# Transposing only the rows that an expert block has

## The edit

The transposition reads `rows` partitions of the gathered tile, takes the top left `rows` x `rows` corner of the identity, and writes `rows` columns of each 128-column slot in PSUM. Its number of rows is that of the coming block, so the loop hands that on, and the last two main blocks get a loop of their own, since the block behind them has 128 rows.

```diff
             if first % 2:
-                body(first, first % 2)
+                body(first, first % 2, capacity(first), capacity(first + 1))
                 first += 1
-            ends = [b for b, rows in CAPACITY if b > first] + [MAIN_BLOCKS]
+            ends = [b for b, rows in CAPACITY if b > first] + [MAIN_BLOCKS - 2, MAIN_BLOCKS]
             for start, end in zip([first] + ends[:-1], ends):
                 with eng.Fori(0, (end - start) // 2) as i:
                     for j in range(2):
-                        body(2 * i + (start + j), (start + j) % 2, capacity(start))
+                        body(2 * i + (start + j), (start + j) % 2, capacity(start),
+                             P if j and end == MAIN_BLOCKS else capacity(start))
...
-            def transpose_rows(b, s):
+            def transpose_rows(b, s, rows=P):
                 pe.wait_ge(xg_loaded[s], b * 8 + (16 - 8 * s))
                 for half in range(2):
                     ge(pe, xgT_copied, 2 * b + (half - 1))
                     for k in range(KT // 2):
                         c0 = (half * KT // 2 + k) * P
-                        last = pe.transpose(bank[half][:, k * P:(k + 1) * P], xg[:, s, c0:c0 + P], ident[:, :])
+                        last = pe.transpose(bank[half][:, k * P:k * P + rows], xg[0:rows, s, c0:c0 + P],
+                                            ident[0:rows, 0:rows])
                     last.then_inc(xgT_ready, 1)
...
-            def expert_step(b, s, rows=P):
+            def expert_step(b, s, rows=P, coming=P):
                 first_up(b, s, rows)
                 second_up(b, s, rows)
-                transpose_rows(b + 1, 1 - s)
+                transpose_rows(b + 1, 1 - s, coming)
                 down(b - 1, 1 - s)
```

More of the change, by code:

```diff
@@ L585, in _, with load_expert @@
             used = sp.value_load(blocks_over[0:1, 0:1], min_val=0, max_val=MAX_OVER) + MAIN_BLOCKS
-            def load_expert(b, s, rows=P):
+            def load_expert(b, s, rows=P, coming=P):
                 first = isinstance(b, int) and b < 2
@@ L977, in copy_xgT, with expert_block @@
                                    ACT.Copy).then_inc(xgT_copied, 1)
-            def expert_block(b, s, rows=P):
+            def expert_block(b, s, rows=P, coming=P):
                 act.wait_ge(h1_ready, b + 1)
```

## The computation

```python
def expert_block(args):
    toks, e = args
    xb = x_pad[toks]
    h = jax.nn.silu(xb @ w1[e]) * (xb @ w3[e])
    return h @ w2[e]
```

## Where the time went without the edit

| | us |
|---|---|
| median of three runs | 1643.78 |
| the profiled execution's own time | 1642.99 |
| its span | 1641.4 |
| PE busy | 1534.3 |
| PEld (weight loads, overlapping PE) busy | 990.1 |
| one block of 104 rows, start to start | 19.46 |
| one block of 112 rows, start to start | 20.31 |

### Profiler output for the unedited kernel

One profiled execution on the slowest core, in us unless ns is written; L12 is line 12 of the kernel. 1 busy time (PEld: TensorE's weight loads), 2 busy tenths in 40 slices (PEclk: granted clock), 3 DMA queues, 4 the chain that ended last, 5 costly groups with the idle time before them and its releaser, 6 DMA issues.

```text
span 1641.4 us, 33544 instructions
## 1 busy us (share of the span) xinstructions
PE 1534.3 (93%) x14244; PEld 990.1 (60%) x14244; DVE 518.4 (32%) x1082; ACT 396.1 (24%) x578; POOL 168.9 (10%) x234
## 2 busy tenths in 40 slices
PE   8999999999989998999883999999999999999990
PEld 3444446545545554555442887777777777777860
DVE  3850044535525445434458001111111111111114
ACT  4120044455345434313440100000000000000004
POOL 2010000000000000000102011111111111111110
PEclk9999999999999999999995999999999999999995
DMA  6131132132132314434673899999999999999958
GB/s 225 39 128 65 64 135 79 64 130 84 58 118 71 123 58 162 156 138 177 229 259 128 335 315 345 355 352 355 356 357 343 373 363 364 363 367 360 383 177 319
DMA packets 76482, 364.04 MB, mean 222 GB/s; under 512 B 9816, under 2 KB 22616, under 8 KB 63216
## 3 DMA queue, kind: packets, MB, share of 16 engines
q1 hardware_dynamic: 57488, 300.90, 49.4%
q0 software_dynamic: 18336, 60.41, 12.3%
q10 hardware_dynamic: 576, 1.59, 0.3%
HBM read 299.06 MB, written 63.80 MB: 221 GB/s over the span
## 4 chain that ended last, share of the span: by engine, by line
PE 52%; DMA 3%; DVE 3%; ACT 2%; issue 1%; DVEq 0%; SPq 0%; POOLq 0%; ACTq 0%
PE bank L1801 24%; PE bank L1819 13%; PE bank L1646 7%; DMA wup<-w 2%; PE bank L1708 2%; PE bank L1791 2%; ACT junk L995 1%; PE bank L1720 1%; PE bank L1592 0%; PE bank L1726 0%; DVE wide L1275 0%; DMA x_dram<-mid,sidx 0%; PE bank L1601 0%; DMA mid<-mix_dram 0%; DMA wup<-x_dram 0%
## 5 line engine op out<-in xcount | busy, mean ns | idle before, releaser
L1801 PEld LDWEIGHTS bank<-xgT,wup 128*64 128x64 f32 (+1 forms) x7936 | 418.3, 142 | 27.9 <-issue 21.2
L1801 PE MATMUL bank<-xgT,wup 128*64 128x104 f32 (+2 forms) x7936 | 424.7, 258 | 3.8 <-issue 1.7
L1500 PE MATMUL bank<-wide,mid 128*128 128x512 f32 x960 | 423.8, 597 | 3.7 <-issue 3.7
L1500 PEld LDWEIGHTS bank<-wide,mid 128*128 128x128 f32 x960 | 180.6, 191 | 218.1 <-issue 217.2
L1819 PE MATMUL bank<-wide,hidT 128*128 128x512 f32 x544 | 239.2, 593 | 1.0 <-DVE mid L1446 1.0
L1819 PEld LDWEIGHTS bank<-wide,hidT 128*128 128x128 f32 x544 | 100.9, 191 | 115.5 <-issue 113.7
L1436 DVE TENSOR_TENSOR hidT<-sil,bank 128x512 f32<-128x512 f32 x34 | 23.4, 688 | 395.3 <-PE bank L1801 368.2
L1646 PE MATMUL bank<-early,mid 128*128 128x512 f32 x288 | 127.4, 597 | 0.0
L982 ACT ACTIVATE sil<-bank 128x512 f32<-128x512 f32 x34 | 20.3, 597 | 415.8 <-PE bank L1801 415.8
L1446 DVE TENSOR_SCALAR mid<-bank,gate_of 128x512 f32<-128x512 f32 x68 | 51.0, 751 | 205.2 <-PE bank L1819 205.1
L764 POOL DMA_INDIRECT x_dram<-mid,sidx x34 | 53.2, 1565 | 583.8 <-DVE gidx L1429 501.3
(11 more groups left out here) (225 smaller groups left out, 1254.5 us busy)
## 6 DMA issues: line engine op xcount, KB each, us to landing
wup<-w SPq DMA_DIRECT2D x68, 2048.0 KB, 17.7
wide<-w SPq DMA_DIRECT2D x34, 2048.0 KB, 10.3
u_dram<-ustage POOLq DMA_DIRECT2D x60, 256.0 KB, 2.3
rin<-u_dram SPq DMA_DIRECT2D x60, 256.0 KB, 4.3
mid<-w_in SPq DMA_DIRECT2D x23, 512.0 KB, 3.6
wide<-x_t SPq DMA_DIRECT2D x12, 512.0 KB, 11.3
mix_dram<-mixst POOLq DMA_DIRECT2D x24, 256.0 KB, 2.5
mid<-x_all SPq DMA_DIRECT2D x12, 512.0 KB, 5.4
```

The lines of the kernel that those rows point to most:

```text
L1500: last = pe.matmul(PROJ[u % 3][:, :], wsec[:, slot, k, :], nT[:, k, g * GT:(g + 1) * GT], start=(k == 0), stop=(k == KT - 1))
L1801: last = pe.matmul(bank[out_bank][c0:c0 + wide_tile, f * P:f * P + rows], weights[:, s, k, f * P + c0:f * P + c0 + wide_tile], xgT[:, k, 0 ...
```

## Forecast, written ahead of the run

TensorE, never resting in the expert stage, was taken as the bound. With weight loads holding the transpositions' pace the saving summed to zero, leaving 1643 us, range 1638.5 to 1647.5.

## Timing with the edit

Change in run time: -0.16%.

Over 20 runs of each kernel the median went from 1643.62 us (1640.18 to 1647.54) to 1641.07 us (1638.05 to 1643.81). The ratio is 0.9984 with a 95% interval of 0.9977 to 0.9991: some 2.6 us faster, clear of noise and well inside half a per cent. The profiled execution's span went from 1641.4 to 1638.6 us.

What follows compares the result with a forecast made beforehand.

Steps and rivals of the forecast that it cites:

- sum by columns: Transpositions of the 28 smaller blocks: if moving columns set the pace, 13.6 or 20.4 ns saved each, 3.9 us at most.
- the load alone can hold the pace at 108 ns: Expert-stage transpositions: eight back-to-back weight loads fill 0.86 us, go by their unchanged 128 columns, so nothing is saved.
- The brake: 104-row blocks: full DMA engines, w1 with 0.3 us left; part of 2.4 us becomes waiting, some 2 us stay overall.
- The extra loop for the last two blocks: Last two main blocks: their own loop costs each engine one more loop entry, under 1 us.
- The strongest way to the other side: Smaller blocks: load overlap spoiled, or one DMA wait per block, 28 x 0.3 us = 8 us, 1653 us; slower 0.04.

## Afterwards

### Why the prediction was right or wrong

The prediction said: no change, 1643 us, range 1638.5 to 1647.5, since the weight loads hold the pace of the transpositions and so the sum is zero. The time, 1641.07 us, lies in the range and within half a per cent, but the argument for zero was wrong. The number held because the range was wide enough for the other answer too: 1643 us less the 3.9 us of the whole sum by columns is 1639.1, still inside it.

**The main cause of the outcome: a transposition gets shorter with the block's rows.** The eight of a block take 1.02 us at 128 rows, 0.92 at 112, 0.86 at 104, and 0.65 when cut to 72 rows: 0.83 ns per row and transposition, about two cycles at 2.4 GHz (the granted clock was 1.00 in this stretch). TensorE hardly rests in this stage (2.8 of 314 us in the 104-row blocks before the change), so it starts the next block that much sooner: from block 3 to block 32 the kernel lost 2.60 us in the trace, against 2.55 us between the medians. That the two agree so closely is partly luck, as the trace also has 0.48 us more ahead of block 3 and 0.7 us less behind block 32. The 0.7 us come from a shorter pause ahead of the last down product; whether the loop of its own for the last two blocks brought that is open.

**The step that failed: "the load alone can hold the pace at 108 ns".** It rested on the eight weight loads standing back to back for 0.86 us while the eight matmuls took 0.87 us. When two overlapping streams run at the same pace, the rows don't say which one leads. After the change the eight loads filled 0.74 us, with the same 128 columns each; with 96 columns loaded in place of 128 the eight transpositions took 0.85 us in place of 0.86. So the columns that are loaded do not hold the pace. The prediction cited "TensorE: Matmul & The Clock Gate" of the Trainium skill, section "LDWEIGHTS (loading the stationary operand)", for loads that go by columns, about P / 1.2 ns for P columns, an estimated 107 ns for 128. For ordinary float32 matmuls against the identity the runs agree: 111 ns from load to load, with 104 partitions or 128, and with 32 moving columns as with 104. For transpositions they don't: with the 0.15 us taken off that the eight take longer behind a product of 64-column loads (1.02 us against 0.87 behind 128-column ones), one takes (0.65 - 0.15) / 8 = 63 ns at 72 rows, with the same 128 columns to load. There the measurement decides; the rule was carried to a mode in which it does not hold the pace.

What is not told apart is which side of the square corner counts, the moving columns or the partitions that are loaded, since in this kernel's transposition they are one number. With ordinary matmuls in place of the transpositions, a block's loads took the same 1.86 us with 104 and with 128 partitions, which speaks for the moving columns, but that is the other mode. The price speaks for them too: the down product's 16 matmuls move 512 columns each, with loads of all 128 partitions, and take 6.87 us, which is 0.84 ns a column.

**The sum by columns was nearly right.** It was given as at most 3.9 us, 13.6 and 20.4 ns per transposition at 112 and 104 rows. A block's eight gave 0.10 and 0.16 us, but the step gained only 0.094 and 0.14, as the down product behind them grew by 0.01 and 0.02 us. Over 13 and 15 blocks that is 1.2 + 2.1 = 3.3 us.

**The brake was real, its size is not settled.** It was said that DMA engines at a share of 1.01 and w1 landing 0.3 us ahead of its use would turn part of the 104-row gain into waiting and leave some 2 us. TensorE's pauses between blocks 16 and 32 rose from 2.8 to 3.5 us, by one trace of each kernel, and 2.6 us stayed. With half of each w3 left out, all of these pauses vanished and the kernel took 1637.10 us. With all of w3 and transpositions of 72 rows, this stretch took 1.8 us longer than after the change, though TensorE had less to do. In the 112-row stretch w1 landed after a median 16.3 us before the change, with a step of 20.31 us, so there nothing was given back.

**The extra loop for the last two blocks** was priced under 1 us. On TensorE no step at its entry shows more than a 0.13 us pause, ahead of block 30's gate product. The strongest way to the other side did not come: no wait appeared in every block. It was put at 1653 us, though 8 us on top of 1643.78 make 1652.

### What to carry to other kernels

Two streams of one engine that run back to back at the same pace, here loads and matmuls, do not tell which one leads; look for a row where only one of them has another size before forecasting that a cut brings nothing. Where a stage has both TensorE and the DMA engines full, take the gain per step, subtract the slack of the transfer that is needed next, and count the steps: here 112-row blocks kept all of theirs and 104-row blocks about two thirds, by one trace of each kernel. Once the transfers bind, further cuts of TensorE's work buy waiting: with transpositions of 72 rows the 112-row blocks gained another 2.75 us and the 104-row blocks nothing.

### What the runs showed of the hardware

- A float32 transposition of 128x128 costs about half of the same product as an ordinary matmul: eight took 1.02 us with 128 rows, while eight ordinary ones took 1.98 us, as 16 instructions, though 104 partitions and 128 columns went in. The kernels with ordinary matmuls for the smaller blocks took 22 to 24 us more than the kernel before.
- Pauses that the profile lists as issue (0.92 and 0.52 us ahead of gate products) vanished together with those listed as waits for w1 when half of each w3 was left out: they too came from the weight traffic.
- The shorter the transpositions, the longer the down product that follows: 6.87 us behind 128 rows, 6.89 behind 104, 6.93 behind 72. Its cause was not looked for.
